# Loading an expert row once when several requests of a core name it: head pair 1 lends to head pairs 2 and 3

## The edit

Within a core, a row that is named by several requests of head pair 1, or by head pair 1 and by pair 2 or 3, is loaded once, into the place of one request of head pair 1 (a lender row). Head pair 1's expert numbers are copied to all partitions, and VectorE looks each number of pairs 1, 2 and 3 up in that list of 2,048. A number that is found elsewhere is pushed out of bounds, and the indirect DMA skips that row. The 16 slots of head pair 1 move to places 30, 31, 34, 35, ..., 58, 59. For these slots, TensorE forms the dots of every row with all 64 tokens (transposes of u, then products of two slots together), and one-hot products build the matrix of gates from borrowers and places. Own slots keep the dot on VectorE; the weight and the diagonal move to ScalarE. Three buffers are added to the expert stage, and the routing of pairs 2 and 3 now stands before slots 3 and 9, that of pair 1 right behind that of pair 0. The 32 warming products of TensorE become 8. The diff, cut to its core (VectorE's, ScalarE's and TensorE's parts follow the load's):

```diff
-ROUTE_BEFORE = [0, 4, 16, 32]
-AT_ONCE = SLOTS - 6
+ALONE = TOPK
+LENDER = 1
+LENT = TOPK * P
+EXPERTS = NK * NK
+ASKS = {1: 0, 2: TOPK, 3: 2 * TOPK}
+NASK = 3 * TOPK
+LEND_AT = [30 + 4 * (n // 2) + n % 2 for n in range(TOPK)]
+PAIRS = TOPK // 2
+_own = iter([(hg, k) for hg in (0, 2, 3) for k in range(TOPK)])
+PLAN = [(LENDER, LEND_AT.index(s)) if s in LEND_AT else next(_own) for s in range(SLOTS)]
+IDX_MADE = [0, 2, 3, LENDER]
+SUM_ORDER = []
+for _s in range(SLOTS):
+    if _s not in LEND_AT:
+        SUM_ORDER.append(_s)
+    if _s in LEND_AT[3::2] or _s == LEND_AT[-1] + 2:
+        _b = LEND_AT.index(_s) // 2 - 1 if _s in LEND_AT else PAIRS - 1
+        SUM_ORDER += LEND_AT[2 * _b:2 * _b + 2]
+OWN_SLOTS = [_s for _s in range(SLOTS) if _s not in LEND_AT]
+SUM_AT = [SUM_ORDER.index(_s) for _s in range(SLOTS)]
+ROUTE_2, ROUTE_3, BORROW_3, LEND, HOT_ROWS, G_AT = 3, 9, 14, 18, 21, 22
+TURN_ASKS = HOT_ROWS - 2
+HOT_N = 8
+HOT_CHUNKS = OWN // HOT_N
+FINAL_ROWS = 20
+EXTRA = 3
 LATE = [2, 3, 6, 7]
 BLOCKS = [m for m in range(4 * KC) if m - 3 * KC not in LATE]
 FRONT = D // 4
 ENDS = ((0, 0, 4), (0, 4, 8), (1, 0, 3), (1, 3, 6), (1, 6, 8))
 GATE_DVE = (5, 8)
-WARM = {s: 4 for s in range(SLOTS - 9, SLOTS - 1)}
+WARM = {s: 4 for s in range(SLOTS - 3, SLOTS - 1)}
...
+        SPOTS = RING + EXTRA
+        def spot(s):
+            n = s % SPOTS
+            return extra[n] if n < EXTRA else ring[(NCH + n - EXTRA) % RING]
...
         def wait_free(eng, at):
             before = at - RING
-            if before < 0:
-                return
-            if before >= NCH:
-                eng.wait_ge(v_used, before - NCH + 1)
-            else:
+            if before >= 0:
                 eng.wait_ge(pe_used if STREAM[before][2] == "pe" else dve_used, _use_count(before))
+        def wait_spot(eng, s):
+            if EXTRA <= s < SPOTS:
+                wait_free(eng, NCH + s - EXTRA)
+            elif s >= SPOTS:
+                eng.wait_ge(v_used, SUM_AT[s - SPOTS] + 1 if s - SPOTS < SLOTS else SLOTS)
+        def wait_rows(eng, s):
+            eng.wait_ge(rows_in[s % SPOTS], 16 * (s // SPOTS + 1))
...
             for s in range(SLOTS):
-                at = NCH + s
-                if s == SLOTS // 2:
+                hg, k = PLAN[s]
+                if s == SPOTS + 2:
                     pool.wait_ge(gcol_ready, 2)
                     g.tensor_copy(silu_gate[:, :, :], silu[:, :, 0:1].to_broadcast([P, KC, OWN])).then_inc(silu_gate_ready, 1)
                     g.tensor_tensor(gcol_diag[:, :, :], ident[:, :].unsqueeze(1).to_broadcast([P, KC, P]),
                                     gcol_ffn[:, :].unsqueeze(2).to_broadcast([P, KC, P]), ALU.mult).then_inc(gdiag_ready, 1)
-                if s % 8 == 0:
-                    pool.wait_ge(idx_ready, s // 8 + 1)
-                wait_free(pool, at)
-                g.indirect_dma_start(out=ring[at % RING][:, :], out_offset=None, in_=a["experts"],
-                                     in_offset=bass.IndirectOffsetOnAxis(ap=idx[:, s:s + 1], axis=0),
-                                     ).then_inc(rows_in[s % RING], 16)
+                pool.wait_ge(idx_ready, 1 + k // 8 if hg == 0 else IDX_MADE.index(hg) + 2)
+                wait_spot(pool, s)
+                at = bass.IndirectOffsetOnAxis(ap=idx[:, hg * TOPK + k:hg * TOPK + k + 1], axis=0)
+                if hg == 0 and k < ALONE:
+                    g.indirect_dma_start(out=spot(s)[:, :], out_offset=None, in_=a["experts"],
+                                         in_offset=at).then_inc(rows_in[s % SPOTS], 16)
+                else:
+                    g.indirect_dma_start(out=spot(s)[:, :], out_offset=None, in_=a["experts"], in_offset=at,
+                                         bounds_check=EXPERTS - 1, oob_is_err=False).then_inc(rows_in[s % SPOTS], 16)
...
+            def copy_lent_g(half):
+                act.wait_ge(lent_g_done, (half + 1) * HOT_CHUNKS // 2)
+                f(lent_g.rearrange("p r t -> p t r")[:, half * OWN // 2:(half + 1) * OWN // 2, :],
+                  bank(6 + half).rearrange("p (t r) -> p t r", r=TOPK), ACT.Copy).then_inc(lent_g_ready, 1)
+            def copy_u(n):
+                act.wait_ge(u_turned, n + 1)
+                if n >= 2:
+                    act.wait_ge(lent_dots_done, n // 2)
+                f(u_t[:, :, n % 2, :], banks2(4 + n % 2 * 2, D).rearrange("p (k e) -> p k e", e=P), ACT.Copy).then_inc(u_t_ready, 1)
+            def lent_gelu(b):
+                act.wait_ge(lent_dots_done, b + 1)
+                f(gel_lent[:, :], ps[0:OWN, 3, 0:2 * P], ACT.Gelu).then_inc(gel_lent_ready, 1)
+            def expert_weight(s):
+                hg, k = PLAN[s]
+                dots = s - sum(at < s for at in LEND_AT)
+                act.wait_ge(dot_ready, dots + 1)
+                step.link(f(gel[:, s:s + 1], dot[:, s:s + 1], ACT.Gelu))
+                act.wait_ge(gate_ready, IDX_MADE.index(hg) + 1)
+                step.link(f(weight[:, s:s + 1], gel[:, s:s + 1], ACT.Copy, scale=gate[:, hg, k:k + 1]))
+                if dots >= 4:
+                    act.wait_ge(v_used, SUM_AT[OWN_SLOTS[dots - 4]] + 1)
+                f(diag[dots % 4][:, :], fold[:, 0:OWN], ACT.Copy, scale=weight[:, s:s + 1]).then_inc(diag_ready, 1)
+            act.wait_ge(fold_ready, 2)
+            gate_e(0)
+            gate_e(LENDER)
...
+            def spread_lent():
+                dve.wait_ge(pool_made, 1)
+                ids = lent[:, LENT + ASKS[LENDER]:LENT + ASKS[LENDER] + TOPK]
+                v.tensor_tensor(lent_diag[:, :, :], ident[:, :].unsqueeze(1).to_broadcast([P, TOPK, P]),
+                                ids.unsqueeze(2).to_broadcast([P, TOPK, P]), ALU.mult).then_inc(lent_diag_ready, 1)
+            def search(hg):
+                dve.wait_ge(lent_ready, 2)
+                x = ASKS[hg]
+                for at in range(x, x + TOPK, 8):
+                    step.add(v.max_index(found[:, at:at + 8], lent[:, LENT + at:LENT + at + 8], lent[:, 0:LENT + at + 8]))
+                step.sync()
+                return slice(x, x + TOPK), lent[:, LENT + x:LENT + x + TOPK]
+            def borrow(hg):
+                at, ids = search(hg)
+                step.add(v.tensor_scalar(not_lent[:, at], found[:, at], float(LENT), None, ALU.is_ge))
+                step.link(v.tensor_scalar(is_lent[:, at], found[:, at], float(LENT), None, ALU.is_lt))
+                cols = slice(hg * TOPK, (hg + 1) * TOPK)
+                v.scalar_tensor_tensor(out=idx[:, cols], in0=is_lent[:, at], scalar=float(EXPERTS), in1=ids,
+                                       op0=ALU.mult, op1=ALU.add).then_inc(idx_ready, 1)
+            def lend():
+                dve.wait_ge(pool_made, 5)
+                at, ids = search(LENDER)
+                step.link(v.tensor_tensor(is_lent[:, at], found[:, at], place[:, :], ALU.not_equal))
+                v.scalar_tensor_tensor(out=idx[:, LENDER * TOPK:(LENDER + 1) * TOPK], in0=is_lent[:, at], scalar=float(EXPERTS),
+                                       in1=ids, op0=ALU.mult, op1=ALU.add).then_inc(idx_ready, 1)
+            def keep_own(hg):
+                x = ASKS[hg]
+                gate_norm(hg)
+                dve.wait_ge(pool_made, 5)
+                step.link(v.tensor_copy(asks[:, 2, x:x + TOPK], gate[:, hg, :]))
+                if hg == LENDER:
+                    return
+                v.tensor_tensor(gate[:, hg, :], gate[:, hg, :], not_lent[:, x:x + TOPK], ALU.mult).then_inc(gate_ready, 1)
+            def ask():
+                step.add(v.tensor_scalar(found_p[:, :], found[:, :], P - 1, None, ALU.bitwise_and))
+                step.add(v.tensor_scalar(found_r[:, :], found[:, :], P.bit_length() - 1, None, ALU.logical_shift_right))
+                step.sync()
+                v.tensor_copy(asks[:, 0, 0:NASK], found_p[:, :]).then_inc(asks_ready, 1)
+                v.tensor_copy(asks[:, 1, 0:NASK], found_r[:, :]).then_inc(asks_ready, 1)
+            def one_hot_rows():
+                dve.wait_ge(asks_t_ready, 1)
+                step.link(v.tensor_tensor(hot_r[:, :, :], asks_t[:, 1, :].unsqueeze(2).to_broadcast([P, OWN, TOPK]),
+                                          alike("iota").unsqueeze(1).to_broadcast([P, OWN, TOPK]), ALU.is_equal))
+                v.tensor_tensor(hot_r[:, :, :], hot_r[:, :, :], asks_t[:, 2, :].unsqueeze(2).to_broadcast([P, OWN, TOPK]),
+                                ALU.mult).then_inc(hot_ready, 1)
+            def one_hot_places(c):
+                if c == 0:
+                    dve.wait_ge(pool_made, 5)
+                if c >= 2:
+                    dve.wait_ge(lent_g_done, c - 1)
+                v.tensor_tensor(hot_p[c % 2][:, :, :],
+                                asks_t[:, 0, c * HOT_N:(c + 1) * HOT_N].unsqueeze(2).to_broadcast([P, HOT_N, P]),
+                                along[:, :].unsqueeze(1).to_broadcast([P, HOT_N, P]), ALU.is_equal).then_inc(hot_ready, 1)
             def expert_dot(s):
```

(235 more changed lines are left out.)

82 lines of the change are left out of this document (54 added, 28 removed).

## The computation

```python
def peer_ffn(h, peer_wq, peer_keys, peer_u, peer_v):
    ...
    def chunk(xc):
        q = (xc @ peer_wq).reshape(n_tok, PEER_HEADS, 2, PEER_HALF)
        s = jnp.einsum('thpc,pnc->thpn', q, peer_keys).astype(jnp.float32)
        s_top, i_top = lax.top_k(s, PEER_TOPK)                      # 16 of 128, twice
        cand = s_top[..., 0, :, None] + s_top[..., 1, None, :]
        cand_idx = i_top[..., 0, :, None] * N_KEYS + i_top[..., 1, None, :]
        best, pos = lax.top_k(cand.reshape(...), PEER_TOPK)         # 16 of 256
        experts = jnp.take_along_axis(cand_idx.reshape(...), pos, axis=-1)
        g = jax.nn.softmax(best, axis=-1)
        u = peer_u[experts]                                         # rows of 1,024 float32
        v = peer_v[experts]
        a = jax.nn.gelu(jnp.einsum('thkd,td->thk', u, xc), approximate=False) * g
        return jnp.einsum('thk,thkd->td', a, v)
```

## Baseline

| | before |
| --- | --- |
| time, median of 3 runs (lowest to highest) | 396.68 us (392.87 to 400.85) |
| profiled execution, span of its slowest core | 390.4 us |
| spans of the 8 cores | 388.3 to 390.4 us |
| busy: TensorE, VectorE, ScalarE, GpSimd | 262.8, 222.9, 71.2, 98.6 us |
| moved by DMA, mean rate | 126.95 MB, 325 GB/s |
| first and last issue of an expert load | 170.6 and 352.4 us |

### Its profile

One profiled execution on the slowest core, in us unless ns is written; L12 is line 12 of the kernel. 1 busy time (PEld: TensorE's weight loads), 2 busy tenths in 40 slices (PEclk: granted clock), 3 DMA queues, 4 the chain that ended last, 5 costly groups with the idle time before them and its releaser, 6 DMA issues.

```text
span 390.4 us, 4182 instructions; the slowest of 8 cores (388.3 to 390.4 us)
## 1 busy us (share of the span) xinstructions
PE 262.8 (67%) x1546; PEld 135.2 (35%) x1546; DVE 222.9 (57%) x549; ACT 71.2 (18%) x179; POOL 98.6 (25%) x93
## 2 busy tenths in 40 slices
PE   1978798459889696996507661653607566665996
PEld 1567587326546655664101000110001011001654
DVE  0132657952681368285798469764698444444445
ACT  3132233211240103023411012000111000000102
POOL 0000001960001000046215440652315344442100
PEclk9998989869999988799658555866657555555999
DMA  7999999999999999999999999999999999999994
GB/s 193 315 323 340 337 333 335 339 335 332 322 335 326 343 337 336 331 345 322 334 333 340 338 323 350 328 340 331 336 336 335 335 337 336 336 334 332 334 306 153
DMA packets 18156, 126.95 MB, mean 325 GB/s; under 512 B 2052, under 2 KB 2438, under 8 KB 3160
## 3 DMA queue, kind: packets, MB, share of 16 engines
q0 software_dynamic: 9744, 69.21, 52.5%
q1 hardware_dynamic: 8208, 57.28, 44.3%
q10 hardware_dynamic: 184, 0.20, 0.2%
HBM read 126.42 MB, written 0.26 MB: 324 GB/s over the span
## 4 chain that ended last, share of the span: by engine, by line
DMA 52%; PE 29%; DVE 11%; issue 4%; ACT 2%; SPq 1%; POOL 0%; DVEq 0%
DMA ring<-in_experts,idx 35%; DMA ring<-in_ada_mix 6%; DMA ring<-in_gate_end 6%; PE ps L1150 6%; DMA ring<-in_ada_rows 5%; PE ps L1082 4%; PE ps L1337 4%; PE ps L1138 2%; PE ps L1234 1%; PE ps L1036 1%; PE ps L1158 1%; PE ps L1203 1%; DVE rot_a L771 1%; PE ps L1247 1%; DVE ring L961 1%
## 5 line engine op out<-in xcount | busy, mean ns | idle before, releaser
L1337 PE MATMUL ps<-ring,diag 128*64 128x512 f32 x256 | 100.9, 899 | 86.0 <-DVE diag L969 85.8
L961 DVE SCALAR_TENSOR_TENSOR ring<-ring,hf_tok 128x1024 f32<-128x1024 f32 x64 | 78.8, 1233 | 70.1 <-DMA ring<-in_experts,idx 70.0
L500 POOL DMA_INDIRECT ring<-in_experts,idx x64 | 72.3, 1129 | 159.2 <-PE ps L1337 98.8
L1337 PEld LDWEIGHTS ps<-ring,diag 128*64 128x64 f32 x256 | 18.0, 179 | 160.6 <-DVE diag L969 156.0
L650 ACT ACTIVATE gel<-dot 128x1 f32<-128x1 f32 x64 | 13.0, 203 | 150.0 <-DVE ring L961 150.0
L703 DVE SCALAR_TENSOR_TENSOR ring<-ring,silu_row 128x1024 f32<-128x1024 f32 x28 | 33.1, 1222 | 8.5 <-DMA ring<-in_ada_rows 8.5
L969 DVE TENSOR_SCALAR diag<-fold,gel,gate 128x64 f32<-128x64 f32 x64 | 22.0, 344 | 1.4 <-ACT gel L650 1.4
L1082 PE MATMUL ps<-w_kva,x_t 128*128 128x192 f32 x96 | 19.8, 362 | 2.2 <-DVE w_kva L722 2.2
L1082 PEld LDWEIGHTS ps<-w_kva,x_t 128*128 128x128 f32 x96 | 17.9, 214 | 4.7 <-issue 3.3
L1150 PE MATMUL ps<-ring,h_own 128*64 128x256 f32 x128 | 15.4, 385 | 0.0
L1150 PE MATMUL ps<-ring,hfd 128*64 128x256 f32 x128 | 15.0, 388 | 0.0
(11 more groups left out here) (242 smaller groups left out, 357.8 us busy)
## 6 DMA issues: line engine op xcount, KB each, us to landing
ring<-in_ada_rows SPq DMA_DIRECT2D x14, 1024.0 KB, 29.5
ring<-in_ada_mix SPq DMA_DIRECT2D x8, 1024.0 KB, 26.2
ring<-in_w_gate SPq DMA_DIRECT2D x8, 1024.0 KB, 29.5
ring<-in_wq SPq DMA_DIRECT2D x8, 1024.0 KB, 21.6
ring<-in_w_poolx SPq DMA_DIRECT2D x4, 1024.0 KB, 17.1
ring<-in_w_out SPq DMA_DIRECT2D x4, 1024.0 KB, 14.4
x_t<-in_x_t SPq DMA_DIRECT2D x3, 1024.0 KB, 20.8
ring<-in_uqk SPq DMA_DIRECT2D x2, 1024.0 KB, 32.7
```

What stands on the lines that cost most here:

```text
L500: g.indirect_dma_start(out=ring[at % RING][:, :], out_offset=None, in_=a["experts"], in_offset=bass.IndirectOffsetOnAxis(ap=idx[:, s:s + 1 ...
L961: v.scalar_tensor_tensor(out=u, in0=u, scalar=1.0, in1=hf_tok[:, :], op0=ALU.mult, op1=ALU.mult, accum_out=dot[:, s:s + 1]).then_inc(dot_r ...
L1337: ins = mm(ps[half * OWN:(half + 1) * OWN, 2, :], diag[s % 4][:, :], rows[:, half * D // 2:(half + 1) * D // 2], start=(s == 0), stop=(s = ...
```

## Timing with the edit

The edit cost 4.3% of the run time.

| | before | after |
| --- | --- | --- |
| time, median of 6 runs (lowest to highest) | 398.31 us (392.87 to 400.85) | 414.49 us (410.18 to 420.29) |
| ratio of after to before, 95% interval | | 1.043 [1.035, 1.052] |
| span of core 0 in the profiled execution | 389.2 us | 405.1 us |
| moved by the queue of the expert loads, core 0 | 69.21 MB | 63.07 MB |
| share of the 16 DMA engines' span that it took, core 0 | 52.9% | 46.8% |

The change made the kernel slower by about 4%.

The account below looks back on a forecast made before the run. The prediction took the DMA engines' expert loads to bound the kernel: 396.7 us, less 21 us for skipped rows, plus 4 us for stalls and a longer tail, gave about 379 us, range 370 to 394 us.

Parts of the forecast that it names:

- That the DMA engines bound the stage, so fewer bytes mean less time: Expert loads: DMA engines set the pace, busy share 0.98 from 220 to 240 us; the change removes bytes from that path.
- The size of the saving: Expert loads: 850 rows of 8 KB skipped, 7.0 MB, 21 us at 335 GB/s; 640 rows would give 16 us.
- TensorE's added work: Lender transposes and pair products, slots 30 to 59: 28 us at full clock, near 55 at half, mostly hidden.
- 4 us for stalls and a longer tail: Whole kernel: 4 us added back to the forecast time after the 21 us saving.
- That the clock would rise: TensorE in the lender stretch: clock expected to rise, since a stretch with TensorE busy throughout shows 0.92.
- That the second routing hides behind three more buffers: Ahead of the first dot: a second routing is added, hidden if three more buffers keep loads queued.
- The way to the other side: Lender stretch: waits on ScalarE's copies keep TensorE's clock low, 110 us not 100; starved loads add 10; near 408 us.

## Review

### Why the prediction was wrong

**The outcome.** Forecast were 379 us (the sum 396.7 - 21 + 4 gives 379.7), in a range of 370 to 394 us, and a chance of 0.70 for faster by over 2%. Measured were 414.5 us and a ratio of 1.043 [1.035, 1.052], slower.

**The main cause.** TensorE became the bound from slot 22 of 64 on. It got two new stages between its in-order sums of the weighted rows: the one-hot products that build the gate matrix (5.44 us a slot at a granted clock of 0.50, against about 2.9 us of loads) and the lender pairs' transposes and products (9.97 us for four slots). The buffers came free too late and the DMA engines stood idle for 24.5 us. The gate stretch emptied the queue of loads. Behind it no load was issued for 20 us (306.95 to 327.29 us), as the buffers of the first two lender slots came free only after the next pair's transposes. In the rest of the pair stage TensorE needed less than the 11.6 us that four loads take, but it worked off slots that were already loaded and never waited for bytes. On chips where the kernel before took 388 to 389 us and the change 410.4 us, the idle time fell to 5.6 us and the time to 394.6 us with only one of eight gate products made; with the pairs' work cut to an eighth alone, the time fell to 401.0 us; with both cuts, to 383.0 us, 1.3% under the kernel before. The order of the sums was not changed in any run, so what it costs by itself is open.

**That the DMA engines bound the stage, so fewer bytes mean less time.** True of the kernel before (share 0.98), not of the one after. With all rows loaded again the changed kernel took 410.3 us, and 410.4 us with them skipped: the saving was worth nothing. The chain of waits shows why: from 277 us on to the final normalisation it is TensorE's work with short waits on ScalarE, and holds no load.

**The size of the saving.** 850 rows and 7.0 MB were estimated, 21 us. Measured were 750 rows and 6.14 MB on core 0: the count was near. (For evenly spread choices the prediction named 640 rows; 12% of 4,096 and 6% of 2,048 are 614.) A skipped row is not free: it stays in the queue as a packet under 512 B. The expert loads' queue took 50.5% of 403.1 us with all rows and 46.6% of 405.4 us without, 14.7 us less, where 6.14 MB at 335 GB/s would be 18.3 us.

**TensorE's added work.** The prediction let most of it hide behind the loads and took back 4 us for stalls and a longer tail; this is the step that failed, and in two terms. The gate matrix was left out of the sum: 64 products, 25.5 us of TensorE busy between 270 and 312 us. And the pairs' products were taken as half of a row of 3.63 us for 32 matmuls; they took 3.23 us for half as many at full clock. The row's matmuls write the two halves of the partitions in turn and take 113 ns each, the pairs' write one half alone and take 202 ns each. The eight pairs were put at 28 us in all at full clock, and with 2 x 1.02 + 3.23 us each they make 42 us.

**That the clock would rise.** The prediction read 0.92 from a stretch in which TensorE was busy throughout, and took a busy TensorE for a fast one. In the pair stage the clock did rise to 1.00 (2.4 GHz). In the gate stretch the clock fell to 0.50 (1.2 GHz), while TensorE was busy 10.00 of 10 us. With the same products made 64 columns wide instead of 16 the clock was 1.00, a chunk took 1.94 us instead of 3.53 us, and the kernel 398.5 us instead of 410.4 us. The Trainium skill (TensorE: Matmul & The Clock Gate, Part 1: The HAM clock gate) states that a monitor sets the clock by how busy TensorE has recently been, with 1.2 and 2.4 GHz as the two states. The two levels agree with this case; its busy time, if it is read as the profile's, does not, as 10.00 of 10 us at 0.50 shows.

**That the second routing hides behind three more buffers.** It did as far as the DMA engines are concerned: their share was 0.97 or more up to 290 us. But with the searches it used up the slack that the gate stretch then needed. With each search made twice, 13.9 us more of VectorE made the kernel 12 us slower.

**The way to the other side.** The sentence on it named low clock, a lender stretch paced by TensorE and 408 us. That was nearly what happened (410 to 414 us), but it blamed waits on ScalarE's copies. The copies cost little: TensorE waited 1.1 us for that of the gate matrix and 1.1 us for that of the first pair's rows, both before 316 us, and from 320 to 390 us 2.5 us in all for ScalarE's weight diagonals. Its own work held it.

### What to carry to other kernels

A change that trades bytes for compute is paid only while the DMA engines stay the bound: add up, by stretch, what each in-order engine must do per buffer, and compare it with the time that a buffer takes to load. Here eight slots at 5.44 us against 2.9 us used up what was queued, whatever the bytes. Ask also when each buffer comes free: a use that is put off stops the loads behind it, here for 20 us. One test prices such a saving: give the bytes back and change nothing else. Cost every added product by a row of its own shape and placement, and do not read a high clock off a high busy share.

### What the runs showed of the hardware that was not expected

- Gate products of 16 columns, back to back with the sums: granted clock 0.50 while TensorE was busy 10.00 of 10 us (280 to 300 us). The same number of products, nearly all at 64 columns: 1.00 (280 to 300 us), and 1.94 us instead of 3.53 us for 16 of them.
- A row that an indirect load skips by its bounds check remains a packet: 18,161 packets with and without 750 skipped rows, 2,052 under 512 B with all rows loaded. From 14.7 us less over 16 engines for 750 rows, skipping a row saves 0.31 us of an engine; a loaded one takes 0.39 us at 335 GB/s over 16 engines. So a skipped one still takes about 0.08 us, an estimate.
- 16 float32 matmuls of 64 x 256 outputs into one half of the partitions took 3.23 us at full clock, and 32 that change between the halves 3.63 us. That the halves are the reason was not tested.
